# Four real transforms of twice folded rows in place of a radix-4 complex stage, with the mirrored rows stored reversed

**Trace summary.** The page is one execution under the profiler, slowest core; times in us unless marked ns, Lnnn a source line. Parts: engine busy times, 40 slices in busy tenths (PEclk is TensorE's granted clock), DMA queues, the critical chain, the costliest instruction groups (busy, mean ns, idle before and its releaser), DMA issues. The chain is left out here.

```text
span 3865.8 us, 40676 instructions
## 1 busy us (share of the span) xinstructions
PE 3364.3 (87%) x14793; PEld 2545.4 (66%) x14793; DVE 1450.3 (38%) x2512; ACT 896.0 (23%) x1459; POOL 787.0 (20%) x839
## 2 busy tenths in 40 slices
PE   4949999999987999764994997999997886999799
PEld 2738887788875666542893886778885333666587
DVE  0014334223205667477451223572000100777633
ACT  1022221211102333330222233220011000444400
POOL 2043222111112122244344221111110001000021
PEclk7679999999998999776896998999999998999999
DMA  5333333312116341323003565222222015566375
GB/s 165 115 135 94 98 99 100 134 66 85 66 69 132 83 91 50 97 54 61 7 11 103 159 190 184 88 95 90 87 76 99 0 57 141 118 154 139 81 203 155
DMA packets 311376, 389.53 MB, mean 101 GB/s; under 512 B 86357, under 2 KB 243141, under 8 KB 296133
## 3 DMA queue, kind: packets, MB, share of 16 engines
q1 hardware_dynamic: 295200, 383.52, 34.6%
q10 hardware_dynamic: 16016, 3.95, 0.6%
HBM read 251.75 MB, written 135.66 MB: 100 GB/s over the span
## 5 line engine op out<-in xcount | busy, mean ns | idle before, releaser
L611 PE MATMUL f_psum_out<-f_x_high,f_w_high 128*128 128x512 f32 x1440 | 567.3, 394 | 33.5 <-DVE f_x_low L594 25.0
L611 PE MATMUL f_psum_out<-f_x_low,f_w_high 128*128 128x512 f32 x1440 | 563.2, 391 | 0.0
L611 PE MATMUL f_psum_out<-f_x_high,f_w_low 128*128 128x512 f32 x1440 | 562.9, 391 | 0.0
L611 PEld LDWEIGHTS f_psum_out<-f_x_high,f_w_high 128*128 128x128 f32 x1440 | 272.1, 189 | 93.8 <-issue 18.8
L611 PEld LDWEIGHTS f_psum_out<-f_x_low,f_w_high 128*128 128x128 f32 x1440 | 272.1, 189 | 57.5 <-issue 1.7
L611 PEld LDWEIGHTS f_psum_out<-f_x_high,f_w_low 128*128 128x128 f32 x1440 | 272.1, 189 | 57.3
L1346 PE MATMUL nbr_psum_o<-nbr_probT,nbr_v 128*128 128x512 f32 (+3 forms) x576 | 236.5, 492 | 0.1
L481 PE MATMUL p_psum_proj<-p_w_high,p_h_high 128*128 128x512 f32 x512 | 208.3, 407 | 19.5 <-POOL p_w_low L296 10.6
L602 POOL CAST f_w_high<-f_w 128x1024 fp32r<-128x1024 f32 x45 | 46.8, 1040 | 768.4 <-PE f_psum_out L611 553.7
L481 PE MATMUL p_psum_proj<-p_w_low,p_h_high 128*128 128x512 f32 x512 | 202.4, 395 | 0.0
L481 PE MATMUL p_psum_proj<-p_w_high,p_h_low 128*128 128x512 f32 x512 | 202.1, 395 | 0.0
(11 more groups left out here) (521 smaller groups left out, 6326.0 us busy)
## 6 DMA issues: line engine op xcount, KB each, us to landing
f_w<-in_w_fm SPq DMA_DIRECT2D x45, 512.0 KB, 5.7
ada_w<-in_w_ada SPq DMA_DIRECT2D x6, 2048.0 KB, 17.2
scratch_qkmT<-p_qkT_out SPq DMA_DIRECT2D x32, 384.0 KB, 4.8
scratch_z1T<-f_out SPq DMA_DIRECT2D x10, 1024.0 KB, 4.8
p_z<-scratch_z1T SPq DMA_DIRECT2D x16, 640.0 KB, 5.9
p_xt<-in_x SPq DMA_DIRECT2D x16, 512.0 KB, 4.0
p_staging<-in_w_tok SPq DMA_DIRECT2D x8, 1024.0 KB, 5.7
scratch_hT<-p_h_slot SPq DMA_DIRECT2D x16, 512.0 KB, 3.2
```

Source lines behind the costliest of these rows:

```text
L611: last = nc.tensor.matmul(self.p_out[b][:, at], self.w_parts[b][w_part][:, k, :], self.x_parts[x_part][:, k, at], start=(k == 0 and i == 0 ...
```

**Old kernel.**

| what | before |
|---|---|
| median of 3 runs | 3858.91 us (3851.91 to 3866.0) |
| the profiled execution's own time | 3867.51 us |
| span of its trace | 3865.8 us |
| mean granted TensorE clock | 0.912 |
| TensorE busy (matmul) | 3364.3 us, 87% of the span |
| VectorE, ScalarE, GpSimd busy | 38%, 23%, 20% |
| DMA | 389.53 MB, mean 101 GB/s |

**Computes.**

```python
def _fourier(u, w_four):
    b, l, _ = u.shape
    ug = u.reshape(b, l, F_GROUPS, F_GROUP_DIM).astype(jnp.float32)
    y = jnp.real(jnp.fft.fft2(ug, axes=(1, 3))) * ((l * F_GROUP_DIM) ** -0.5)
    y = y.reshape(b, l, F_WIDTH).astype(u.dtype)
    return y @ w_four
...
        f_out = _fourier(fx_in, w_four[l]) * jax.nn.silu(fx_gate)
        na_out = _neighbourhood_attention(qx, kx, vx, kc, vc, rel_bias[l]) * jax.nn.silu(nx_gate)
        x_new = x + g_x * (jnp.concatenate([f_out, na_out], axis=-1) @ w_out[l])
```

**Modification.** The real input is folded twice: token t with its mirror T - t, and these with the half shift T/2. Each chunk of 128 positions gives four folds, two even ones that meet only the cosine weights and two odd ones that meet only the sine weights: 16 products a chunk. Token T/4 has no place in the chunks; it becomes a row of its own, as does output row 0. The second half forms, for each parity of the output row and each of four blocks, a sum of cosines (4 products, and for even rows one more for the row of token T/4) and a sum of sines (4 products). Their difference is a block of rows and their sum is the block of the mirrored rows, which lies in reversed order and is stored in two parts. The last stage turns the upper eight tiles with a flipped identity, by an ordinary fp32 product in place of a transpose. The weights of the Fourier stage are loaded at the start of the feature pass, and the input arrives in two halves. The folds and the output tiles are double buffered.

Lines that the change removes can be seen in the listing above and are mostly left out here.

```diff
-def feature_pass_2(nc, d, g, ph, fp):
+def feature_pass_2(nc, d, g, ph, fp, next_weights):
...
             sp.dma_start(gain[:], d["qk_gain2"]).then_inc(const_in, 16)
+            next_weights(sp)
...
+QUARTER = T // 4
+NQ_T = QUARTER // P
+PARITIES = 2
+class Fourier:
+    def __init__(self, nc):
+        self.ph = Phase(nc, "four")
+        self.ch, self.w4 = self.ph.sb("ch", [P, 2, P], side="right"), self.ph.sb("w4", [P, FK, D2], side="right")
+        self.const_in = self.ph.sem("const_in")
+    def load_weights(self, sp, d):
+        sp.dma_start(self.ch[:], d["dft_channels"]).then_inc(self.const_in, 16)
+        sp.dma_start(self.w4[:], d["w_four"].rearrange("(k p) c -> p k c", p=P)).then_inc(self.const_in, 16)
...
+def fourier(nc, d, g, at_start):
...
+    u, wcs = sb("u", [P, FK, T + 1]), sb("wcs", [P, 2, FK, D2])
+    sums, differences = ([sb(f"{n}{i}", [P, FK, P]) for i in range(2)] for n in ("sum", "difference"))
+    fold = [sb(f"fold{b}", [P, 4, FK, P]) for b in range(2)]
+    middle, middle_row = sb("middle", [P, FK, 1]), sb("middle_row", [1, D2])
+    zz = sb("zz", [P, 4, NQ_T, D2])
+    cs = [sb(f"cs{b}", [P, NQ_T, 2, P]) for b in range(2)]
+    turns, scale = sb("turns", [1, P]), sb("scale", [P, 1])
+    sines = [sb(f"sines{b}", [P, D2]) for b in range(2)]
+    out = [[sb(f"out{b}_{i}", [P, D2]) for i in range(2)] for b in range(2)]
...
+    GROUPS_OUT = [(parity, b) for parity in range(PARITIES) for b in range(NQ_T)]
+    STORES = 3
...
+            f_in = d["f_inT"].rearrange("(k p) t -> p k t", p=P)
+            eighth = QUARTER // 2
+            for n, runs in enumerate((((0, eighth), (3 * eighth, 5 * eighth), (7 * eighth, T)),
+                                      ((eighth, 3 * eighth), (5 * eighth, 7 * eighth)))):
+                for lo, hi in runs:
+                    sp.dma_start(u[:, :, lo:hi], f_in[:, :, lo:hi]).then_inc(half_in[n], 16)
+            def load(i):
+                if i >= 2:
+                    sp.wait_ge(sin_ready, i - 1)
+                sp.dma_start(cs[i % 2][:].rearrange("p n s m -> p (n s m)"), d["dft_tokens"][i]).then_inc(cs_in[i % 2], 16)
+            sp.dma_start(turns[:], d["dft_turns"]).then_inc(turns_in, 16)
+            load(0)
+            load(1)
+            y2 = d["y2"].rearrange("(r j) c -> j r c", j=PARITIES)
+            sp.wait_ge(row_kept, 1)
+            sp.dma_start(d["y2"][0:1, :], first_row[:]).then_inc(row_stored, 16)
+            for i, (parity, b) in enumerate(GROUPS_OUT):
+                if i + 2 < len(GROUPS_OUT):
+                    load(i + 2)
+                sp.wait_ge(out_ready, i + 1)
+                direct, mirrored = out[i % 2]
+                first = b * P + 1 - parity
+                rows = P - 1 if first + P > QUARTER else P
+                sp.dma_start(y2[parity, first:first + rows], direct[0:rows, :]).then_inc(stored[i % 2], 16)
+                for half in range(2):
+                    to = 960 - b * P - half * P + half * HD
+                    sp.dma_start(y2[1 - parity, to:to + HD], mirrored[half * HD:(half + 1) * HD, :]).then_inc(stored[i % 2], 16)
...
+        @block.gpsimd
+        def _(pool):
+            nc.gpsimd.memset(u[:, :, T:T + 1], 0.0)
+            pool.drain().then_inc(padded, 1)
+            nc.gpsimd.memset(scale[:], (T * P) ** -0.5)
+            pool.drain().then_inc(scaled, 1)
...
                 for k in range(FK):
                     last = nc.tensor.matmul(p_b[i * FK + k][:], ch[:, i, :], w4[:, k, :], start=True, stop=True)
-            last.then_inc(w_ready, 1)
+                last.then_inc(w_ready, 1)
+            for a in range(NQ_T):
                 for f in range(4):
+                    if f % 2 == 0:
+                        pe.wait_ge(even_ready if f == 0 else odd_ready, a + 1)
+                    if a == 0:
+                        pe.wait_ge(c_copied, 1)
+                        pe.wait_ge(s_copied, 1)
+                    if a >= 2:
+                        pe.wait_ge(z_even_kept if f < 2 else z_odd_kept, 2 * (a - 2) + f % 2 + 1)
+                    for k in range(FK):
+                        last = nc.tensor.matmul(p_b[a % 2 * 4 + f][:], fold[a % 2][:, f, k, :], wcs[:, f // 2, k, :],
+                                                start=(k == 0), stop=(k == FK - 1))
+                    last.then_inc(z_ready, 1)
+            pe.wait_ge(middle_ready, 1)
+            pe.wait_ge(z_even_kept, 2 * (NQ_T - 1))
+            for k in range(FK):
+                last = nc.tensor.matmul(p_b[0][0:1, :], middle[:, k, :], wcs[:, 0, k, :], start=(k == 0), stop=(k == FK - 1))
+            last.then_inc(middle_out, 1)
+            pe.wait_ge(z_even_kept, 2 * NQ_T)
+            pe.wait_ge(z_odd_kept, 2 * NQ_T)
+            pe.wait_ge(middle_kept, 1)
+            pe.wait_ge(scaled, 1)
+            for a in range(NQ_T):
+                nc.tensor.matmul(p_b[7][0:1, :], scale[:], zz[:, 0, a, :], start=(a == 0), stop=False)
+            nc.tensor.matmul(p_b[7][0:1, :], scale[0:1, :], middle_row[:], start=False, stop=True).then_inc(row_out, 1)
+            pe.wait_ge(turns_in, 16)
+            for i, (parity, b) in enumerate(GROUPS_OUT):
+                pe.wait_ge(cs_in[i % 2], 16 * (i // 2 + 1))
+                if i >= 2:
+                    pe.wait_ge(out_ready, i - 1)
+                cosines, of_sines = p_b[i % 2], p_b[2 + i % 2]
+                for a in range(NQ_T):
+                    last = nc.tensor.matmul(cosines[:], cs[i % 2][:, a, 0, :], zz[:, parity, a, :], start=(a == 0),
+                                            stop=(parity == 1 and a == NQ_T - 1))
+                if parity == 0:
+                    last = nc.tensor.matmul(cosines[:], turns[:], middle_row[:], start=False, stop=True)
+                last.then_inc(cos_ready, 1)
+                for a in range(NQ_T):
+                    last = nc.tensor.matmul(of_sines[:], cs[i % 2][:, a, 1, :], zz[:, 2 + parity, a, :], start=(a == 0),
+                                            stop=(a == NQ_T - 1))
+                last.then_inc(sin_ready, 1)
...
             act.wait_ge(w_ready, 1)
+            for k in range(FK):
+                nc.scalar.activation(wcs[:, 0, k, :], p_b[k][:], ACT.Copy)
+            act.drain().then_inc(c_copied, 1)
+            for a in range(NQ_T):
                 for f in range(2):
+                    act.wait_ge(z_ready, 4 * a + f + 1)
+                    nc.scalar.activation(zz[:, f, a, :], p_b[a % 2 * 4 + f][:], ACT.Copy).then_inc(z_even_kept, 1)
+            act.wait_ge(middle_out, 1)
+            nc.scalar.activation(middle_row[:], p_b[0][0:1, :], ACT.Copy).then_inc(middle_kept, 1)
+            act.wait_ge(row_out, 1)
+            nc.scalar.activation(first_row[:], p_b[7][0:1, :], ACT.Copy).then_inc(row_kept, 1)
+            for i in range(len(GROUPS_OUT)):
+                act.wait_ge(sin_ready, i + 1)
+                if i >= 2:
+                    act.wait_ge(out_ready, i - 1)
+                nc.scalar.activation(sines[i % 2][:], p_b[2 + i % 2][:], ACT.Copy).then_inc(sines_kept, 1)
...
         def _(dve):
+            dve.wait_ge(w_ready, 2)
+            for k in range(FK):
+                nc.vector.tensor_copy(wcs[:, 1, k, :], p_b[FK + k][:])
+            dve.drain().then_inc(s_copied, 1)
+            dve.wait_ge(padded, 1)
+            def one(t):
+                return u[:, :, t:t + 1]
+            def folds(a):
+                near = [u[:, :, at:at + P] for at in (a * P, T // 2 + a * P)]
+                far = [u[:, :, at:at - P:-1] for at in (T - a * P, T // 2 - a * P)]
+                dve.wait_ge(half_in[a // 2], 16 * (3 - a // 2))
+                if a >= 2:
+                    dve.wait_ge(z_ready, 4 * (a - 1))
+                if a == 2:
+                    nc.vector.tensor_tensor(middle[:], one(QUARTER), one(3 * QUARTER), ALU.add).then_inc(middle_ready, 1)
+                to = fold[a % 2]
+                nc.vector.tensor_tensor(sums[0][:], near[0], far[0], ALU.add)
+                nc.vector.tensor_tensor(sums[1][:], far[1], near[1], ALU.add)
                 dve.drain()
+                nc.vector.tensor_tensor(to[:, 0], sums[0][:], sums[1][:], ALU.add)
+                nc.vector.tensor_tensor(to[:, 1], sums[0][:], sums[1][:], ALU.subtract)
+                dve.drain()
+                if a == 0:
+                    nc.vector.tensor_tensor(to[:, 0, :, 0:1], one(0), one(T // 2), ALU.add)
+                    nc.vector.tensor_tensor(to[:, 1, :, 0:1], one(0), one(T // 2), ALU.subtract)
+                    dve.drain()
+                dve.sem_inc(even_ready, 1)
+                nc.vector.tensor_tensor(differences[0][:], near[0], far[0], ALU.subtract)
+                nc.vector.tensor_tensor(differences[1][:], far[1], near[1], ALU.subtract)
+                dve.drain()
+                nc.vector.tensor_tensor(to[:, 2], differences[0][:], differences[1][:], ALU.subtract)
+                nc.vector.tensor_tensor(to[:, 3], differences[0][:], differences[1][:], ALU.add)
```

(114 more changed lines are left out.)

**After the run.** Change in run time: -3.3%.

The changed kernel takes 3737.46 us (median of four runs, 3736.03 to 3740.8) against 3862.45 us for the kernel before in the same comparison: a ratio of 0.9669, with a 95% interval of 0.9647 to 0.9690, which is 125 us less (120 to 136 us by the interval).

The account below looks back on a forecast made before the run. TensorE was taken to set the end in the Fourier stage. Terms summed as 99 + 31 + 8 + 3 - 2.5 - 7 = 131 us, so 3859 becomes 3728 us, range 3708 to 3750.

Parts of the forecast that it names:

- the rival, that waits and schedule carry most of it: Fourier stage, Theory B of the experiments: mainly waits and schedule were saved; fewer products alone leave TensorE waiting; no chance given.
- 115 fewer products, 99 us, at 0.865 us each: Fourier stage on TensorE: 115 fewer fp32 products of 512 columns, two passes and 0.865 us each, save 99 us.
- The folds' waits, 25 us, and 6 us of slower passes: Fold chunks: double buffering leaves only the first wait for VectorE, saving 25 us, and some 6 us of slower restarts.
- The first fold product 8 us earlier, because the weights come early and only half the input is awaited: Head of the Fourier stage: the weight load's 14.9 us wait goes; first fold product some 8 us earlier, not 15.
- Between the halves 3 us: Between the Fourier stage's two halves: 4.4 us become about 1, saving 3 us.
- No wait in the second half: Second half of the Fourier stage: the forecast counted 68 products there and listed no wait.
- A tail longer by 2.5 us: End of the Fourier stage: the last combination and three stores per group add some 2.5 us.
- Flipped turns, about 1 us a tile, 7 us: Stage with the turns: two-pass products replace transposes, about 1 us more for each of eight tiles, 7 us added.
- The way to a slower end, by the clock: Fourier stage: shorter groups leave TensorE at slower passes throughout, about 283 against 272 us, near 3870 us; slower, chance 0.02.

**Why the prediction was right, and where its terms were not.**

**Main cause.** The change saved 125 us (ratio 0.9669, 0.9647 to 0.9690; forecast 131 us, 3728 us, in a range of 3708 to 3750) mainly because TensorE does 115 fewer fp32 products of 512 columns in a stage where it sets the end, at 0.858 us each: 99 us of the 131 us by which the stage became shorter. Half of the products left out of the old kernel, with half of their table load and nothing else changed, took 112 us off it (105 us of the stage, for 128 products), while its waits for VectorE stayed as they were, 30.6 us for 30.4. With 112 of the products put back into the new kernel, as work done twice, the stage grew by 93 us, 92 of them in the folds and the second half. Products and time thus go together from either side, and the rival, that waits and schedule carry most of it, is out: with the products put back, 37 us of the stage stay saved, nearly 3 of them by products that were not put back.

Step by step, as the forecast put it:

- *115 fewer products, 99 us, at 0.865 us each.* Held. The spacing after is 3.43 us for eight passes, 0.858 us a product; 0.865 came of dividing the whole length of a row by its passes, which counts the end of the last pass as well. An fp32r product of the same 512 columns starts every 0.227 us in the feature pass, so an fp32 one costs 3.8 times as much. The Trainium skill, FP8 and Floating Point Precision, TensorE Precision Notes, counts four passes through the array for true FP32; the trace agrees in time, though it shows two records a product.
- *The folds' waits, 25 us, and 6 us of slower passes.* The waits held: three of 8.4 us are gone, 25 us. The slower passes were mis-sized: the old folds ran 6.9 us over their 109.8 us of full-speed passes and the new ones 3.1 us over 54.9, so 3.8 us came back, not 6; over the four traces with these folds they ran 1.9 to 3.1 us over, which makes it 4 to 5 us. Before each start TensorE had stood still for 5 to 8 us, and the first passes then ran at the lower of its two levels (1220 ns against 592). TensorE's granted clock was 0.95 over one old chunk of 29 us and 0.95 over all 58 us of the new folds: as large a part of either was slow, but the new stretch is half as long. With each chunk folded only after the banks are emptied, in the new kernel, three waits of 3.4 us and 4.6 us of slow passes came back.
- *The first fold product 8 us earlier, because the weights come early and only half the input is awaited.* Mis-sized: 5.9 us. The forecast left out that VectorE in the new kernel first empties four banks of weight products (2.5 us) and only then folds; its first fold starts 0.19 us after that copy, without a wait for the input. So 5.8 us of copies and folds stand behind the weight products and set the start. With the weight load alone put back into the stage, 6.1 us came back, so the gain needs the early weights. What the input in halves adds to them no run shows; from the landing times of its loads it is some 2 us, by estimate.
- *Between the halves 3 us.* Held: 4.4 us of wait became 1.2 us, beside 7.7 us for nine products with a single row or column, counted at the price of full ones.
- *No wait in the second half.* The forecast put this at nothing without a reason, and missed: TensorE waited 2.9 us for the load of the cosine and sine table behind one store of 127 rows. With that store made 128 rows, the wait went and the half took 60.2 us in place of 63.4.
- *A tail longer by 2.5 us.* Held: it was 3.0.
- *Flipped turns, about 1 us a tile, 7 us.* Mis-sized by a factor of two: 0.46 us a tile, 3.7 us. The forecast had set the 0.60 us that four transposes last against a guessed price of the flipped turns; the spacing to the next product is 0.35 us for four transposes and 0.81 us for four fp32 products of 128 columns, so eight passes of 0.1 us. With all tiles turned by transposes, the last stage was again as long as in the kernel before (206.7 and 206.5 us, against 210.3).
- *The way to a slower end, by the clock.* Did not come: the second half, in its shorter groups of products, runs at a granted clock of 1.00.

The terms' errors (2 us each for slow passes and for the start, 3 us for the table, less 3 us too much for the turns) cancel to 4 us: 127 us in the stage and the last one together, against 131. That they cancel is luck; the range was kept by the 99 us of the products and the 25 us of the waits. The measured 125 us with its interval (120 to 136) can't tell the two apart.

**What to carry to other kernels.**

Where one engine runs a stage without gaps, a forecast by counting its instructions and taking their spacing (not their duration) from the trace was good to a few per cent here; the uncertain terms were the restarts after waits and the new transfers that the faster engine met. A symmetry that halves the products is worth its odd rows, but each odd row costs full price in products, and an odd row count in a transfer may cost more than the row. Read which chain ends last at the start of a stage before crediting an earlier load, and read it in the new kernel: undoing one of two changes that act together shows that it is needed, not that the other is idle.

**What the runs showed of the hardware.**

One row less made a store six times as long: 128 rows of 2 KB land in 2.2 us (median of the others), while the store of 127 rows was issued at 3079.16 us and held up VectorE until 3092.57, 13 us. From 3080 to 3084.4 us all transfers together moved 18 GB/s. Issuing the two stores behind it took 4.9 us in place of 1.1, and a table load issued behind it landed after 9.3 us in place of 3.3. The Trainium skill, DMA: Bandwidth & Descriptors, in the section on why a DMA increments its semaphore by 16, says that the number of DMA engines is the largest up to 16 that divides the slowest dimension of both sides, and that 127 partitions get one. The trace agrees: from 3080 to 3084.4 us the busy share of the 16 DMA engines was 0.06, which is one of 16. With 128 rows the store landed like the others, in 2.1 us.

An fp32 product with one stationary column, or with a single row on both sides, took 592 and 640 ns a record (medians), no less than the 592 of a full one; the weight load was shorter for the single column (84 ns in place of 190).
